# Hybrid decoder layer on eight cores: projection units of the first stage moved one step, weight and table loads reordered

**Trace summary.** The page is one execution under the profiler, slowest core; times in us unless marked ns, Lnnn a source line. Parts: engine busy times, 40 slices in busy tenths (PEclk is TensorE's granted clock), DMA queues, the critical chain, the costliest instruction groups (busy, mean ns, idle before and its releaser), DMA issues.

```text
span 2745.2 us, 65591 instructions; the slowest of 8 cores (2729.0 to 2745.2 us)
## 1 busy us (share of the span) xinstructions
PE 2619.4 (95%) x24189; PEld 1966.6 (72%) x24340; DVE 1415.1 (52%) x2688; ACT 1240.5 (45%) x2263; POOL 564.1 (21%) x359
## 2 busy tenths in 40 slices
PE   3989999999999999999999899899999999999996
PEld 2867777777777787777777666588888888854442
DVE  5876666533543444456655611567767767720004
ACT  5864544345555555554444533544444444422111
POOL 2112122200110010111211066811111111124223
PEclk9999999999999999999999999999999999999998
DMA  8752233202311121132322565246444444355453
GB/s 248 240 192 92 85 101 96 93 21 81 111 60 43 65 81 51 54 96 94 103 91 64 194 229 184 78 160 211 143 151 145 149 154 154 135 188 180 170 199 141
DMA packets 83129, 351.91 MB, mean 128 GB/s; under 512 B 9856, under 2 KB 26496, under 8 KB 56576
## 3 DMA queue, kind: packets, MB, share of 16 engines
q1 hardware_dynamic: 82816, 347.70, 37.9%
HBM read 326.86 MB, written 20.81 MB: 127 GB/s over the span
## 4 chain that ended last, share of the span: by engine, by line
PE 91%; DVE 3%; issue 2%; DMA 1%; ACT 1%; SPq 1%; POOL 0%; DVEq 0%; ACTq 0%; POOLq 0%
PE ps L1030 23%; PE ps L701 20%; PE ps L711 16%; PE ps L1046 10%; PE ps L810 5%; PE ps L832 4%; PE ps L957 4%; PE ps L812 2%; PE ps L1055 1%; PE ps L839 1%; DVE sb_dacc L1438 1%; PE ps L919 1%; PE ps L937 1%; DVE sb_h L1621 1%; DMA sb_stage<-wh 1%
## 5 line engine op out<-in xcount | busy, mean ns | idle before, releaser
L1438 DVE TENSOR_TENSOR sb_dacc<-sb_P,sb_dacc 128x516 f32<-128x516 bf16 x576 | 425.5, 739 | 321.6 <-ACT sb_P L1122 212.7
L711 PE MATMUL ps<-sb_wv,sb_xnT 128*128 128x128 bf16 x7808 | 483.0, 219 | 0.4 <-ACT sb_V L1093 0.3
L711 PEld LDWEIGHTS ps<-sb_wv,sb_xnT 128*128 128x128 bf16 x7808 | 459.3, 98 | 13.8 <-issue 2.1
L701 PE MATMUL ps<-sb_xnT,sb_wk 128*128 128x512 bf16 x1838 | 443.8, 381 | 9.6 <-DVE sb_xnT L1467 2.9
L701 PEld LDWEIGHTS ps<-sb_xnT,sb_wk 128*128 128x128 bf16 x1952 | 189.5, 98 | 184.9 <-issue 8.1
L1288 ACT ACTIVATE sb_y<-sb_t,sb_convb,sb_convw 128x512 f32<-128x512 f32 x176 | 143.2, 814 | 360.5 <-DVE sb_t L1590 360.4
L810 PE MATMUL ps<-sb_q,sb_kT 128*128 128x258 bf16 (+1 forms) x1280 | 273.4, 270 | 11.9 <-ACT sb_P L1116 7.8
L1046 PE MATMUL ps<-sb_aT,sb_wd 128*128 128x512 bf16 x1207 | 264.6, 379 | 1.3
L1116 ACT ACTIVATE sb_P<-ps 128x516 bf16<-128x516 f32 x288 | 172.0, 599 | 188.8 <-PE ps L812 167.5
L832 PE MATMUL ps<-sb_P,sb_V 128*128 128x258 bf16 (+1 forms) x1280 | 243.3, 272 | 10.5 <-DVE sb_P L1408 9.5
L589 POOL TENSOR_TENSOR sb_cs<-sb_kbf,sb_cs 128x512 f32<-128x512 bf16 (+1 forms) x96 | 102.5, 1068 | 595.9 <-ACT sb_kbf L1085 595.9
(11 more groups left out here) (188 smaller groups left out, 3675.1 us busy)
## 6 DMA issues: line engine op xcount, KB each, us to landing
sb_ws<-wup SPq DMA_DIRECT2D x88, 1024.0 KB, 5.0
sb_stage<-wh SPq DMA_DIRECT2D x50, 1024.0 KB, 5.3
sb_ws<-wdn SPq DMA_DIRECT2D x64, 704.0 KB, 6.7
sb_cs<-csk SPq DMA_DIRECT2D x64, 512.0 KB, 3.6
sb_xnT<-xr SPq DMA_DIRECT2D x20, 1024.0 KB, 8.7
sb_ws<-wo SPq DMA_DIRECT2D x16, 1024.0 KB, 5.9
sb_cs<-csq SPq DMA_DIRECT2D x32, 258.0 KB, 2.7
sb_hT<-xh SPq DMA_DIRECT2D x4, 2064.0 KB, 32.8
```

The lines of the kernel that those rows point to most:

```text
L701: ins = pe.matmul(ps[:, BANK[i], 0:n], lhsT=w[:, kc, :], rhs=xnT[:, kc, c0:c0 + n], start=(kc == 0), stop=(kc == KC - 1))
L711: ins = pe.matmul(ps[:, BANK[i], 128 * t:128 * t + 128], lhsT=xnT[:, kc, c0:c0 + 128], rhs=w[:, kc, :], start=(kc == 0), stop=(kc == KC - 1))
L1438: dve.tensor_tensor(out=dacc[:], in0=P[:], in1=dacc[:], op=ALU.add).then_inc(s_da, 1)
```

**Starting point.**

| what | value |
|---|---|
| time, median of 3 runs | 2881.07 us (2744.41 to 3109.41) |
| time of the profiled execution | 2746.28 us |
| span of the profiled execution, slowest core | 2745.2 us |
| PE (TensorE matmul) busy | 2619.4 us, 95% |
| DVE (VectorE) / ACT (ScalarE) / POOL (GpSimd) busy | 52% / 45% / 21% |
| DMA | 351.91 MB, mean 128 GB/s |

**Reference program.**

```python
def rmsnorm(x, g):
    xf = x.astype(jnp.float32)
    y = xf * lax.rsqrt(jnp.mean(xf * xf, axis=-1, keepdims=True) + RMS_EPS)
    return (y * g.astype(jnp.float32)).astype(x.dtype)

def reference(...):
    ...
    xn = rmsnorm(h, attn_norm_g[l])
    proj = xn @ w_in[l]
    qa, ka, va, qf, kf, vf, zf = jnp.split(proj, splits, axis=-1)
    qa = rope(split_heads(qa, N_MOBA_HEADS), pos)
    ka = rope(split_heads(ka, N_MOBA_HEADS), pos)
    va = split_heads(va, N_MOBA_HEADS)
    o_moba = moba_attention(qa, ka, va)
    log_f = jax.nn.log_sigmoid(zf.astype(jnp.float32) + b_f[l].astype(jnp.float32))
    o_fox = forgetting_attention(...)
    h = h + concat(merge_heads(o_moba), merge_heads(o_fox)) @ w_o[l]
    h = h + cross_attention(...)
    h = h + conv_ffn(...)
    return rmsnorm(h, final_norm_g)
```

**Patch.** The units of a group of four tiles stand one step sooner, and their order within a group becomes K with v of the group before, V, z with Q, k. SyncE issues tile 1 ahead of the first weights, both first rotary tables behind tile 3, and the other four weights behind tiles 4, 6, 7 and 8 instead of 3, 4, 5 and 6. The stage has one step less at its end.

```diff
 NT = 32
-PRO = {NT + 4: ['T0', 'T1']}
+PRO = {NT + 3: ['T0', 'T1']}
 for _g in range(8):
-    PRO[4 * _g + 5] = ['K%d' % _g]
-    PRO[4 * _g + 6] = ['V%d' % _g] + (['G0'] if _g == 7 else [])
-    PRO[4 * _g + 7] = (['k%d' % _g] if _g < 6 else []) + ['z%d' % _g]
-    PRO[4 * _g + 8] = PRO.get(4 * _g + 8, []) + (['v%d' % _g] if _g < 6 else []) + (['Q%d' % (_g // 2)] if _g % 2 == 0 else [])
-NPRO = NT + 5
+    PRO[4 * _g + 4] = ['K%d' % _g] + (['v%d' % (_g - 1)] if 1 <= _g < 7 else [])
+    PRO[4 * _g + 5] = ['V%d' % _g] + (['G0'] if _g == 7 else [])
+    PRO[4 * _g + 6] = ['z%d' % _g] + (['Q%d' % (_g // 2)] if _g % 2 == 0 else [])
+    if _g < 6:
+        PRO[4 * _g + 7] = ['k%d' % _g]
+NPRO = NT + 4
...
+        sp_x(1)
         sp_stage(('w', 0, 0))
-        sp_x(1)
-        sp_cs(0, 0)
-        sp_cs(0, 1)
         for n in range(2, NPRO):
             if n < NT:
                 sp_x(n)
-            if n in (3, 4, 5, 6):
-                sp_stage(STG[n - 2])
+            if n == 3:
+                sp_cs(0, 0)
+                sp_cs(0, 1)
+            if n in (4, 6, 7, 8):
+                sp_stage(STG[(4, 6, 7, 8).index(n) + 1])
...
-            if n == NT + 3:
+            if n == NT + 2:
                 dve_choose(0)
```

**Effect.** The edit cost 0.88% of the run time.

The changed kernel takes 2770.47 us (median), the kernel before 2746.18 us in the runs beside it: ratio 1.0088, 95% interval 1.0068 to 1.0107, so about 24 us slower.

The account below looks back on a forecast made before the run. The prediction took PE as the bound from about 75 us on, so the sum was one of waits: 4 to 8 us lost at the start, 5 to 10 in five groups, put as 2746 + 11 = 2757 us; range 2728 to 2885 us.

Parts of the forecast that it names:

- The start was to lose 4 to 8 us: Start of the first stage: late Q weights and VectorE's held rotary sum eat the earlier tiles' gain; 4 to 8 us lost.
- the gain of the earlier tiles: Start of the first stage: tiles 1 to 8 precede up to three weight loads; first K unit about 10 us sooner.
- the late weights of Q: Start: Q's weights come last, behind tile 8; their cast ends near 67 us, against about 61 before.
- Each group was to lose 1 to 2 us: Groups of four tiles: K soon after its last tile, one step with only gate logits; 5 to 10 us in five groups.
- The tail was to hang on a late tile load as before: End of the first stage: still hangs on a late tile load, as before; no loss or gain given.
- The strongest way to the other side: First stage: waits at a group's start hide behind PE's queue; 10 of 30.6 us come back, 2736 us.

**Why the prediction was right in direction and wrong in size.**

**What decided.** The main cause of the 24 us is the new grouping of the units within four tiles, not that they stand sooner and not the loads. With the units of before all one step sooner and the old loads the kernel took 1.0007 of before; with the new grouping and the old loads 1.0077; the new loads alone took 1.0026; both together 1.0088. So grouping makes about 0.7% of 2746 us, 19 us. The loads make some 3 us (1.0088 against 1.0077, and 2.6 us by the medians of the kernel with the new loads alone; its ratio gives 7 us). The new grouping without the step sooner was not run, so a part that needs both is not ruled out.

**The start was to lose 4 to 8 us, the gain of the earlier tiles eaten by the late weights of Q: the mechanism was right, the size too small, and a part of the cause was missed.** The gain came: the first K unit began 10.3 us sooner, and about 10 had been forecast. The weights of Q0 were cast last, and the first cosine product began at 67.57 us, as forecast (67), against 60.85 before. VectorE stood 23.47 us ahead of the rotary sum behind it, 1.89 us before. But by the start of K1, the K unit of the second group, the kernel was behind by 9.4 us (mean of eight cores, `v0` and one sum counted as still to do). With that product ahead of the last cast K1 began 5.0 us sooner and 6 us of the whole came back, while PE still waited 16.3 us for Q0's weights. The forecast missed that the new grouping puts `v0`, which could run, behind K1, which waits 5.50 us: PE works its list in order. With `v` ahead of K, K1's wait fell to 1.50 us, and 5.6 of the 9.4 us were left. With the old loads and the new grouping 4.4 us were left.

**Each group was to lose 1 to 2 us, 5 to 10 us in five groups: right for PE's waits, but the slower matmuls behind waits were in no term.** The five groups from K1 to K6 took 104.1 us before and 117.3 us after (means of eight cores), 13.2 us more; 117.5 us with the old loads, so the loads have no part in it, and 106.5 us with the old grouping one step sooner. PE's waits in them grew by 8.0 us, from 0.8 to 8.8, inside the forecast 5 to 10. The other 5 us are the same matmuls taking longer. Three things showed in the rows:

- A step with only the gate logits was over before the next squares: PE then waited 1.10 and 0.33 us, and such waits make 4.2 us in the five groups. On all eight cores every wait for squares between K1 and K6 stands right behind a step with `z` alone. One sum and `z` take PE 2.7 us (144.07 to 146.74 us), while ScalarE began the squares of two tiles running 3.7 us apart (146.66 and 150.37 us). Steps with `z` and Q, 1.92 us longer, had no such wait.
- K units waited 4.4 us for their last tile. Here the forecast had only a part of the reason, that K stands one step after its tile. K3 and K5, the K units behind a Q, waited 1.80 us each on all eight cores, and K2, K4 and K6 0.8 us together on the mean.
- After some waits the granted clock was lower: it was 0.55 on the mean while 16 matmuls of 512 columns took 6.25 us (K1, behind 5.50 us of waiting) and 0.75 while the same number took 4.74 us (103.36 us), where 1.00 gives 3.61. Behind the 1.80 us of K3 they took 3.61 all the same.

With `v` ahead of K the waits ahead of K3, K4 and K5 went, and five groups took 112.6 us. The 8.5 us by which that still exceeds the 104.1 us of before are again about half waits for squares (4.5 us, 0.6 before) and half longer matmuls. No run changed the step with `z` alone or the place of Q by itself.

The 1.80 us have a chain of their own, here that of the changed kernel ahead of K3:

```profile
125.23 0.40 ACT sb_kbf L1087
...
125.76 1.99 POOL sb_cs L591
...
127.91 0.06 DVE sb_q L1354
...
128.52 2.97 DVE sb_xnT L1466 x11
131.49 0.61 DVE sb_xnT L1469
...
132.35 2.75 PE ps L703 x12
```

The new grouping moves Q up two steps, and so its rotary work on VectorE from behind the group's last tile to ahead of it. That tile now waits for ScalarE's copy of Q and GpSimd's cosine product, and K for the tile. With the old grouping one step sooner, where Q's work stood behind the last tile, K3 and K5 did not wait.

**The tail was to hang on a late tile load as before, so the sum had nothing for it: wrong.** The last K waited 6.44 us for its tile, 2.94 us before, now behind the same chain of Q's copy, product and sum (the product of the last Q took 2.12 us) and not behind a load. From K6 to the first score matmul 3.7 us more were lost than before, the work moved there set aside.

**The sum.** The forecast was 11 us more, 2757 us. Its terms spanned 9 to 18 us, and 11 is on the low side of them. Measured were 24 us in the times and 26.3 us in the profiled runs: 9.4 at the start (4 to 8 put), 13.2 in five groups (5 to 10 put), 3.7 at the end (nothing put). That 2770 us lies in the stated range of 2728 to 2885 us is owed to the range, whose upper end came from the scatter of the runs before and not from the terms. The strongest way to the other side, that the waits hide behind PE's queue, did not come about: the sums of PE wait for squares, and the kernel's two half-tile buffers let ScalarE square only one tile ahead, so a short step of PE leaves nothing in store.

**The clock.** In the changed kernel PE stood 17.12 us, and then the granted clock was 0.50 (1.2 GHz) while Q0's 16 matmuls of 258 columns ran (67.75 to 71.10 us). They took 3.60 us, against 1.92 us in a later group (168.95 us), where the granted clock was 1.00, the full 2.4 GHz. The Trainium skill, "TensorE: Matmul & The Clock Gate", section "What's actually happening", says that the default state is throttled and that activity releases the throttle. The trace agrees: here the wait was paid twice, as idle time and in the matmuls behind it.

**What to carry to other kernels.**

When several engines go through one pipeline in list order, moving work a step sooner may be free while regrouping it is not, as here (1.0007 against 1.0077). Look for steps of the bounding engine that are shorter than the other engines' turn for one tile (here 2.7 against 3.7 us), and do not put work that can run behind work that waits. Before a unit is moved, follow its by-products through the other engines' lists (here the rotary work of Q, which slid ahead of the norm that the next unit waits for). And a wait removed at one place is gained only if what stands next does not wait too: with Q0 moved two steps later PE no longer stood 17.12 us on its weights, but 13.44 us of waiting stood ahead of the next tile's sum of squares, and some 5 us came back.

**What was not expected of the hardware.**

GpSimd's cast of one weight block (128x2048, f32 to bf16) took 3.66 us before, where VectorE normalised a tile at the same time (40.04 to 43.89 us), and 1.89 us in the changed kernel, where VectorE stood idle (49.88 us). Its product of 128x258 took 0.68 us at 77.19 us before and 2.12 us ahead of the last K after. The Trainium skill, "GPSIMD Engine Reference", section "Key points", says that GpSimd shares its SBUF interfaces with VectorE and contends with its instructions that have two SBUF inputs; the normalising instructions read two tensors of SBUF, and these durations agree. At other times it was VectorE that paid:

```profile
38.28 1.89 POOL L579 CAST sb_wv<-sb_stage 128x2048 bf16<-128x2048 f32 x1 [16.18 <-DMA sb_stage<-wh]
```

```profile
38.75 4.47 DVE L1466 SCALAR_TENSOR_TENSOR sb_xnT<-sb_xtN,sb_gains,sb_rs 128x128 bf16<-128x128 f32 x12 [3.15 <-ACT sb_rs L1165]
```

In the changed kernel this cast took 1.89 us, and the twelve normalising instructions beside it took 4.47 us instead of 3.24. No run here changed that overlap alone.
